# A transformer kernel whose first two products are interleaved over the tiles of its input

## The diff under test

The first product pair is now computed by `first_two`: for each tile k of x, three matmuls of g0 and then three of u0, so both weight pieces end together. Pieces 0 and 1 are loaded and split in two parts, columns 0 to 255 and 256 to 1023. x's first tile is the first load of SyncE's queue, and the parts of the weights stand between the tiles of x on both queues. ACT and DVE split part "a" of both pieces after x's first tile, and part "b" after the second. The zeros are four products and not five. After the tiles, ACT and DVE split piece 2 and begin the squares; inside them ACT splits piece 3 after square 3 (it split piece 2 there before, and piece 3 after all squares), and DVE splits piece 3 after addition 4.

```diff
--- before.py
+++ after.py
@@ -306,6 +306,10 @@
         def ps(key):
             return banks[bank_of[key]]
 
+        def first_part(i, part):
+
+            return slice(0, 256) if part == "a" else slice(256, 1024)
+
         def ffn_order(tag):
 
             n = len(blocks[tag])
@@ -393,6 +397,27 @@
                         ins.then_inc(*pe.tick("gemm", ("piece", i), ("gemm", key)))
                 return tiles
 
+            def first_two():
+
+                two = []
+                for what, col in (("g", 0), ("u", DFF)):
+                    take(("f1", what, 0))
+                    two.append((what, *piece("ffn1_wgu", 0, 8, [(col, 128)])))
+                    ends["f1", what, 0] = len(pieces)
+                for k in range(8):
+                    part = "a" if k < 2 else "b"
+                    for what, i, h, lo in two:
+                        out = ps(("f1", what, 0))[:, :]
+                        pe.wait_ge("whi_part", i, part)
+                        pe.wait_ge("hi", "f1", k)
+                        e.matmul(out, h[:, k, :], Hh[:, k, :], start=k == 0, stop=False)
+                        pe.wait_ge("lo", "f1", k)
+                        e.matmul(out, h[:, k, :], Hl[:, k, :], start=False, stop=False)
+                        pe.wait_ge("wlo_part", i, part)
+                        ins = e.matmul(out, lo[:, k, :], Hh[:, k, :], start=False, stop=k == 7)
+                        if k == 7:
+                            ins.then_inc(*pe.tick("gemm", ("piece", i), ("gemm", ("f1", what, 0))))
+
             def columns(key, src, into, nb=4, at_=0):
 
                 for b in range(nb):
@@ -430,6 +455,11 @@
 
                 for what, b in ffn_order(tag):
                     for f in range(f0[tag][b], f0[tag][b] + blocks[tag][b]) if what == "up" else ():
+                        if (tag, f) == ("f1", 0):
+                            first_two()
+                            hooks.pop(0)()
+                            hooks.pop(0)()
+                            continue
                         if glu:
                             gemm((tag, "g", f), wup, 0, 8, [(128 * f, 128)], xh, xl, hname)
                             if hooks:
@@ -445,7 +475,7 @@
 
             b = take("zeros")
             pe.wait_ge("zeros")
-            for _ in range(5):
+            for _ in range(4):
                 ins = e.matmul(b[:, :], scr[5][:, 0:128], scr[5][:, :], start=True, stop=True)
             ins.then_inc(*pe.tick("zeros", ("free", "zeros")))
 
@@ -1011,7 +1041,7 @@
 
             def weights(upto):
 
-                for i in range(before.get("at", 0), min(upto, len(plan))):
+                for i in range(before.get("at", 2), min(upto, len(plan))):
                     c, r = plan[i], i % RAWS
                     if i >= RAWS:
                         sp.wait_ge("whi", i - RAWS)
@@ -1067,7 +1097,15 @@
                 for i in late_pieces()[-3:]:
                     sp.wait_ge("kept", i)
 
-            weights(1)
+            def first_weights(part):
+                cut = first_part(0, part)
+                src = io["w"][0:131072].rearrange("(p f) -> p f", p=128)
+                load(f"w0{part}", raw[0][:, cut], src[:, cut])
+
+            load("x0", x[:, 0, :], x_r[:, 0, :])
+            first_weights("a")
+            load("x1", x[:, 1, :], x_r[:, 1, :])
+            first_weights("b")
             for j in range(3, 8):
                 load(f"x{j}", x[:, j, :], x_r[:, j, :])
             weights(3)
@@ -1116,9 +1154,14 @@
             e = act.e
             before = {}
 
+            def first_weights(i, part):
+                cut = first_part(i, part)
+                act.wait_ge("ld", f"w{i}{part}")
+                e.copy(whi[i][:, cut], raw[i][:, cut]).then_inc(*act.tick("whi", ("whi_part", i, part), *([("whi", i)] if part == "b" else [])))
+
             def weights(upto):
 
-                for i in range(before.get("at", 0), min(upto, len(plan))):
+                for i in range(before.get("at", 2), min(upto, len(plan))):
                     n = plan[i]["n"]
                     act.wait_ge("raw", i)
                     if i >= WS:
@@ -1222,18 +1265,22 @@
 
 
             e.dma_start(gains[:, 0:8], io["gains"][:, 0:8]).then_inc(*act.tick("ld_gains", ("ld", "first"), by=16))
-            for j in range(3):
-                e.dma_start(x[:, j, :], x_r[:, j, :]).then_inc(*act.tick(f"ld_x{j}", ("ld", f"x{j}"), by=16))
-            weights(1)
+            src1 = io["w"][131072:262144].rearrange("(p f) -> p f", p=128)
+            e.dma_start(raw[1][:, 0:256], src1[:, 0:256]).then_inc(*act.tick("ld_w1a", ("ld", "w1a"), by=16))
+            e.dma_start(x[:, 2, :], x_r[:, 2, :]).then_inc(*act.tick("ld_x2", ("ld", "x2"), by=16))
+            e.dma_start(raw[1][:, 256:1024], src1[:, 256:1024]).then_inc(*act.tick("ld_w1b", ("ld", "w1b"), by=16))
             act.wait_ge("ld", "first")
             for j in range(8):
+                if j in (1, 2):
+                    first_weights(0, "ab"[j - 1])
+                    first_weights(1, "ab"[j - 1])
                 act.wait_ge("ld", f"x{j}")
                 e.activation(Hh[:, j, :], x[:, j, :], AF.Copy, scale=gcol("ffn1_norm", j)).then_inc(*act.tick("hi", ("hi", "f1", j)))
-            weights(2)
+            weights(3)
             for j in range(8):
                 squares("f1", j, x[:, j, :])
                 if j == 3:
-                    weights(3)
+                    weights(4)
             act.wait_ge("ld", "gains")
             act.wait_ge("ld", "cg")
 
@@ -1818,9 +1865,16 @@
             e = dve.e
             before = {}
 
+            def first_weights(i, part):
+                cut = first_part(i, part)
+                dve.wait_ge("ld", f"w{i}{part}")
+                dve.wait_ge("whi_part", i, part)
+                e.tensor_tensor(wlo[i][:, cut], raw[i][:, cut], whi[i][:, cut].bitcast(F32), SUB).then_inc(
+                    *dve.tick("wlo", ("wlo_part", i, part), *([("wlo", i)] if part == "b" else [])))
+
             def weights(upto):
 
-                for i in range(before.get("at", 0), min(upto, len(plan))):
+                for i in range(before.get("at", 2), min(upto, len(plan))):
                     n = plan[i]["n"]
                     h, src = whi[i % WS][:, 0:n], raw[i % RAWS][:, 0:n]
                     if not is_early(i):
@@ -1909,12 +1963,17 @@
 
             e.memset(scr[5][:, :], 0.0).then_inc(*dve.tick("zeros", ("zeros",)))
             dve.wait_ge("ld", "first")
-            weights(1)
             for j in range(8):
+                if j in (1, 2):
+                    first_weights(0, "ab"[j - 1])
+                    first_weights(1, "ab"[j - 1])
+                dve.wait_ge("ld", f"x{j}")
                 low_scaled("f1", "ffn1_norm", j, x[:, j, :], Hh, Hl)
-            weights(2)
+            weights(3)
             for j in range(1, 8):
                 add_square("f1", j)
+                if j == 4:
+                    weights(4)
             dve.wait_ge("ld", "cg")
             dve.wait_ge("ld", "gains")
             weights(4)
```

## The computation

```python
def rmsnorm(x, g):
    xf = x.astype(jnp.float32)
    y = xf * lax.rsqrt(jnp.mean(xf * xf, axis=-1, keepdims=True) + EPS) * g.astype(jnp.float32)
    return y.astype(x.dtype)

def swiglu(h, w_gu, w_down):
    g, u = jnp.split(h @ w_gu, 2, axis=-1)
    return (jax.nn.silu(g) * u) @ w_down
...
    for i in range(DEPTH):
        x = x + 0.5 * swiglu(rmsnorm(x, ffn1_norm[i]), ffn1_wgu[i], ffn1_wdown[i])
...
```

## Where the time went without the edit

| what | value |
|---|---|
| median of three runs | 1973.82 us |
| span of the profiled execution | 1973.1 us |
| TensorE (PE) busy | 1956.6 us, 99% |
| VectorE (DVE) busy | 1210.1 us, 61% |
| ScalarE (ACT) busy | 869.2 us, 44% |
| DVE making `wlo` (line 1831), mean of one | 1152 ns |
| ACT making `whi` (line 1126), mean of one | 999 ns |
| TensorE's longest wait after its first instruction | 1.5 us |

### Its profile

The page is one execution under the profiler, slowest core; times in us unless marked ns, Lnnn a source line. Parts: engine busy times, 40 slices in busy tenths (PEclk is TensorE's granted clock), DMA queues, the critical chain, the costliest instruction groups (busy, mean ns, idle before and its releaser), DMA issues. The chain is left out here.

```text
span 1973.1 us, 26314 instructions
## 1 busy us (share of the span) xinstructions
PE 1956.6 (99%) x10250; PEld 1598.9 (81%) x10250; DVE 1210.1 (61%) x1702; ACT 869.2 (44%) x1289; POOL 14.7 (1%) x31
## 2 busy tenths in 40 slices
PE   9999999999999999999999999999999999999998
PEld 7888888888767888888888888787888788888887
DVE  6667565588889645665545456676564456544534
ACT  6544343434777353543323245742654443222222
POOL 0000000000000000000000000010000000000000
PEclk9999999999999999999999999999999999999999
DMA  7898887454333553354555433551143222222231
GB/s 253 299 299 295 288 288 263 158 196 160 127 119 116 192 191 114 122 193 160 174 170 180 137 110 112 194 166 62 53 140 118 96 87 106 96 97 99 93 105 67
DMA packets 91163, 310.57 MB, mean 157 GB/s; under 512 B 10360, under 2 KB 12920, under 8 KB 91040
## 3 DMA queue, kind: packets, MB, share of 16 engines
q1 hardware_dynamic: 89888, 307.50, 45.8%
q10 hardware_dynamic: 1152, 1.38, 0.2%
HBM read 264.72 MB, written 43.53 MB: 156 GB/s over the span
## 5 line engine op out<-in xcount | busy, mean ns | idle before, releaser
L365 PE MATMUL ps<-Hh,whi 128*128 128x512 f32 x1456 | 575.1, 395 | 2.3 <-ACT P L1320 2.1
L369 PE MATMUL ps<-Hh,wlo 128*128 128x512 f32 x1456 | 567.9, 390 | 0.0
L366 PE MATMUL ps<-Hl,whi 128*128 128x512 f32 x1456 | 567.2, 390 | 0.0
L1126 ACT CAST whi<-raw 128x1024 fp32r<-128x1024 f32 (+3 forms) x352 | 350.3, 999 | 373.9 <-PE ps L369 330.8
L1831 DVE TENSOR_TENSOR wlo<-raw,whi 128x1024 fp32r<-128x1024 f32 (+3 forms) x273 | 313.0, 1152 | 156.7 <-ACT whi L1126 150.1
L365 PEld LDWEIGHTS ps<-Hh,whi 128*128 128x128 f32 x1456 | 273.7, 188 | 66.4 <-issue 4.3
L366 PEld LDWEIGHTS ps<-Hl,whi 128*128 128x128 f32 x1456 | 273.8, 188 | 58.1 <-issue 2.4
L369 PEld LDWEIGHTS ps<-Hh,wlo 128*128 128x128 f32 x1456 | 273.6, 188 | 57.7
L1955 DVE SCALAR_TENSOR_TENSOR cacc<-upad,gains,cacc 128x512 f32<-128x512 f32 x232 | 160.2, 745 | 0.7
L1905 DVE SCALAR_TENSOR_TENSOR x<-ps,x 128x512 f32<-128x512 f32 x79 | 54.6, 691 | 149.2 <-PE ps L369 149.2
L1881 DVE TENSOR_TENSOR scr<-ps,Rt 128x512 f32<-128x512 f32 x92 | 63.2, 687 | 54.9 <-PE ps L369 40.4
(11 more groups left out here) (386 smaller groups left out, 2876.4 us busy)
## 6 DMA issues: line engine op xcount, KB each, us to landing
raw<-in_w SPq DMA_DIRECT2D x390, 512.0 KB, 4.2
low_parts<-lo SPq DMA_DIRECT2D x58, 512.0 KB, 4.5
wlo<-low_parts SPq DMA_DIRECT2D x58, 512.0 KB, 3.2
late_low_parts<-lo SPq DMA_DIRECT2D x21, 512.0 KB, 5.2
wlo<-late_low_parts SPq DMA_DIRECT2D x21, 512.0 KB, 3.2
raw<-in_w SPq DMA_DIRECT2D x16, 384.0 KB, 3.1
raw<-in_w SPq DMA_DIRECT2D x17, 256.0 KB, 2.6
out<-y SPq DMA_DIRECT2D x8, 256.0 KB, 2.0
```

The costliest lines, as they stand in the source:

```text
L365: e.matmul(out, h[:, kk, :], a, start=part != "last" and k + kk == 0, stop=False)
L366: e.matmul(out, h[:, kk, :], c, start=False, stop=False)
L369: ins = e.matmul(out, lo[:, kk, :], a, start=False, stop=done)
L1126: e.copy(whi[i % WS][:, 0:n], raw[i % RAWS][:, 0:n]).then_inc(*act.tick("whi", ("whi", i)))
```

## Timing with the edit

About level: a run takes 0.41% more time than it did.

The changed kernel takes 1981.3 us, the median of five runs (1980.57 to 1983.21). The kernel before takes 1973.82 us beside it (1971.84 to 1975.1, five runs). The ratio is 1.0041, 95% interval 1.0029 to 1.0052: slower by 7.5 us.

A forecast was written before the change was run, and what follows sets the result against it. The prediction took TensorE to bound the kernel, busy for 1956.6 of 1973.1 us. A row of means 4.1 us later plus 1.6 us for half pace made 5.7 us: 1979.5 us, between 1976.6 and 1982.2.

The forecast's parts named there:

- The direction and the mechanism: Row of means: slower (chance 0.74), as piece 3's split waits for piece 0's buffers; TensorE then idles some 6 us.
- The end of the first pair: Products g0 and u0 on TensorE: both would end near 19.1 us instead of 20.35.
- the gains it named: Start of TensorE: one product of zeros less, about 0.9 us, and some 0.5 us of waits inside the first 48 matmuls.
- The release alone: Piece 0's buffers, released three matmuls before the end of the pair, near 18.6 us (about 14.5 before).
- The two terms that follow: After piece 0's release: ACT and DVE work until the row of means near 25.0 us, then half pace, taken as 1.6 us.
- The chain from there to the row of means: ACT casts 1.03 us, squares 0.6; DVE adds, splits piece 3 (1.15), adds three more: row of means near 25.0 us.
- The half pace after the idle time: TensorE after idling some 6 us: if it falls back to half pace, 1 to 3 us lost; half taken, 1.6 us.
- The claim that all behind shifts with TensorE: TensorE bounds the kernel, so a delay at its start stays until the end; row of means 4.1 us later.
- The rival way, to 1972.4 us: Earlier TensorE start and early squares hide the stall; only 1.4 us of gains stay, no change by the bound (same: 0.22).

## Review

### Why the prediction was right, and where its terms were off

**Main cause.** The kernel got 7.5 us slower (1973.8 to 1981.3 us) because the sum of squares, which TensorE's row of means for the norm waits for, is done at 27.36 instead of 20.76 us. ScalarE now splits weight piece 3 (makes its rounded copy) between squares 3 and 4, and as there are three buffers this needs the one of piece 0, which interleaving keeps in use until the last matmuls of the pair: ScalarE stands still for 3.60 us, and TensorE then idles for 5.19 us at the row of means. With the splits of piece 3 put back behind the sum and nothing else changed, the kernel took 1976.9 us, and a landmark behind the first block, GpSimd's zeroing of `up`, came at 1222.3 instead of 1228.8 us (1220.6 in the kernel before): 6.5 of 8.2 us. With the pair computed one product after the other and nothing else changed, it took 1977.6 us and the landmark came at 1223.3 us: 5.5 of 8.2 us. By the times it is less, 4.4 and 3.7 of 7.5 us; behind the landmark both of these profiles have a short fall of TensorE's clock that the changed kernel's has not, and their stretch from there to the end is 2.1 and 1.8 us longer. Undoing either half of the combination removes most of the delay at the landmark, so the two shares overlap and don't add up. In all seven profiles the landmark follows the end of the sum at nearly the same distance: 1199.7 to 1199.9 us in the three without half pace behind the row of means or a later wait, 1200.9 to 1201.5 us in the four with one of the two.

**The direction and the mechanism** were as forecast: slower, by the wait of piece 3's split for piece 0, with an idle TensorE of "some 6 us" (measured 5.19 us) and half pace after it. The forecast was 1979.5 us, the measured 1981.3 us: 5.7 us were forecast and 7.5 us came, and the terms below were off both ways.

**The end of the first pair** was mis-sized: forecast 19.1 us (the gains it named, 0.9 and 0.5 us from 20.35 us, would give 18.95), measured 22.3 us (21.92 + 0.39). One product of zeros less gave 1.27 us and not 0.9: its two records at full pace, 0.43 us each, and 0.4 us because full pace came earlier (eight records filled 6.23 us, and 7.50 - 0.86 = 6.64 before). The 0.4 us isn't the change's doing: with the same four zeros these records filled 5.26 to 6.49 us in the other profiles. But tile 2 came late: two splits of 0.8 us each, of the second parts, stand in front of it on ScalarE and waited 1.26 us for their loads, so its high part was begun at 10.47 instead of 8.86 us, and TensorE lost 2.1 us. Another 1.6 us went to half pace inside the pair, for which the forecast had no term. Piece 0 was therefore free near 21.7 and not 18.6 us, and this is how the slow pair costs time: in a profile whose pair had no half pace and ended 1.8 us earlier, the sum was done 1.8 us earlier too. The release alone was forecast 3.1 us too early. The two terms that follow were 0.6 and 0.2 us too large, so the sum of 5.7 us stayed 2.3 us below the 8.0 us of the profiles; the time fell inside the range since that is 5.6 us wide.

**The chain from there to the row of means** was forecast at 6.4 us and took 5.8 us (21.73 to 27.50 us), since the records of squares, additions and the split overlap at their ends, where the forecast added hand-overs. Together the row of means began at 27.50 us; 25.0 was forecast.

**The half pace after the idle time** was given 1 to 3 us, taken as 1.6, from zeros read as 0.75 us a record (their weight loads stand 0.85 us apart at half pace, twice the 0.43 us at full pace); it was 1.4 us, by 3.06 us from the row of means to the fourth matmul of g1 where it was 1.63 us. The granted clock of 27 to 31 us is 0.57, and it was 1.00 there in the kernel before. The Trainium skill, "TensorE: Matmul & The Clock Gate", section "What's actually happening", says that an idle TensorE returns to 1.2 GHz and has to be kept busy to get 2.4; the trace agrees, with a matmul pitch of 0.43 us before the rise and 0.23 us after it.

**The claim that all behind shifts with TensorE** was too narrow. With the row of means moved behind the product g1, TensorE had work in place of the wait, and the kernel still took 1981.2 us: ScalarE makes the norm and only then splits piece 4, at 30.63 us instead of 24.56, and TensorE waited 2.75 us for a later weight piece at 46.88 us. The late sum delays the weights too, so filling TensorE's wait only moved it.

**The rival way, to 1972.4 us**, that an earlier start hides the stall, didn't come about: the release follows the end of the pair, and this moved later. **The order of the splits by itself** costs something as well: put into the kernel before with nothing else changed, it made ScalarE wait for no buffer, but two splits now stood in front of the end of the sum, the row of means came 1.9 us later after a wait of 2.62 us, half pace followed, and the kernel took 1976.8 us, 3.1 us more than the one before beside it.

**What stays open.** With the splits of piece 3 behind the sum, 1.7 us remain at the landmark and 3.2 us in the time. The trace of that run points to ScalarE for the former, not to TensorE's half pace: the splits of the weights' second parts and the wait for their loads stand in front of tile 2, the squares begin at 15.49 instead of 13.49 us, and the sum is done 1.9 us later even without the wait for a buffer. No run put these splits elsewhere, so this is read from the trace and not shown. How much of the times is owed to short falls of the clock far behind the change isn't shown either.

### What to carry to other kernels

Interleaving two products makes the first one end with the second, and so it releases the first one's buffers later (here near 21.7 us, a few matmuls before the end of the pair). Before it is done, look for every instruction that waits for that release, and for what stands behind it in the same engine's program. Refilling a buffer in the middle of a short chain that the bottleneck waits for (here squares and additions for a norm) puts the release on that chain; put behind the chain, the same refill left no wait at the row of means. Filling the bottleneck's wait with other work didn't help here, since the engine that prepares this work stood behind the same chain.

### What the runs showed of the hardware

At full pace (2.4 GHz) the matmuls of 512 columns in the products stand 0.23 us apart here, at half pace (1.2 GHz) 0.43 us, and the granted clock tells the two (1.00 against 0.57 for a window mostly at half pace). TensorE went to half pace after waits of 5.19 us, 2.62 us and 2.75 us for ScalarE or VectorE, and each fall cost about 1.4 to 1.6 us beyond the wait. After the first two it was at half pace from the first matmul on; after the wait of 2.75 us, in the kernel with the row of means behind g1, it ran at full pace for some 2 us in that kernel's profile, with another wait of 0.59 us in it, and fell then. Shorter waits close together did it in some profiles and not in others: after 0.88 and 0.68 us, and after 2.09 and 0.67 us, matmuls of the first pair ran at a pitch of 0.43 us, but after 1.47 and 0.68 us they didn't. So the length of a wait alone doesn't say whether half pace follows. The page "TensorE: Matmul & The Clock Gate" of the Trainium skill, in its section "What's actually happening", calls the number of slow matmuls at a kernel's start "run-variable"; the runs here agree, in that ten records of zeros filled 6.55 us in the kernel before with the other order of splits and 7.50 us in the kernel before itself, whose TensorE programs begin alike, and eight records 5.26 to 6.49 us in the profiles of the changed kernel and of those made from it with four zeros.

Half pace came without a wait too. In the profile before, 24 records of matmuls of 4 columns stand between 1284.37 and 1286.24 us, TensorE waits for no other engine, and from 1287.58 us eight matmuls of 512 columns run at a pitch of 0.43 us. The changed kernel's profile has the same small matmuls at 1292.57 us and no fall behind them. Such a fall is what gives a mean granted clock of 0.97 or 0.98 over 55 to 70 us; the one here cost 1.6 us, a fifth of the effect under study.
